# Loading the last expert's gate and up matrices as alternating halves

**Profiler page.** The page is one execution under the profiler, slowest core; times in us unless marked ns, Lnnn a source line. Parts: engine busy times, 40 slices in busy tenths (PEclk is TensorE's granted clock), DMA queues, the critical chain, the costliest instruction groups (busy, mean ns, idle before and its releaser), DMA issues. The chain is left out here.

```text
span 2228.7 us, 47727 instructions
## 1 busy us (share of the span) xinstructions
PE 1953.3 (88%) x18402; PEld 1360.5 (61%) x18403; DVE 887.6 (40%) x2055; ACT 651.0 (29%) x1249; POOL 233.8 (10%) x445
## 2 busy tenths in 40 slices
PE   6999999999897987887489999999997998967873
PEld 4777677788754544554267776777886555534441
DVE  4685565435521211121448755844454221211112
ACT  3346654233211111110234475432322111111110
POOL 2000000000011211221300000000000222211122
PEclk9999999999998998998789999999998999988996
DMA  9522122224699999999822221121355999999994
GB/s 278 200 81 76 38 76 76 76 76 159 275 389 424 420 425 421 421 425 422 289 66 76 76 76 61 69 98 54 136 219 209 391 422 424 421 421 424 422 422 157
DMA packets 129832, 540.12 MB, mean 242 GB/s; under 512 B 20608, under 2 KB 22848, under 8 KB 110640
## 3 DMA queue, kind: packets, MB, share of 16 engines
q1 hardware_dynamic: 110048, 497.06, 55.6%
q0 software_dynamic: 19456, 41.77, 5.5%
q10 hardware_dynamic: 240, 0.09, 0.0%
HBM read 512.92 MB, written 28.05 MB: 243 GB/s over the span
## 5 line engine op out<-in xcount | busy, mean ns | idle before, releaser
L851 PE MATMUL bank<-hT_r,ring_r 128*128 128x512 f32 x1632 | 535.6, 402 | 13.1 <-DVE ring_r L1260 7.5
L851 PEld LDWEIGHTS bank<-hT_r,ring_r 128*128 128x128 f32 x1632 | 310.7, 190 | 95.5 <-issue 29.7
L851 PE MATMUL bank<-X_r,ring_r 128*128 128x512 f32 x816 | 321.3, 394 | 0.0
L632 POOL DMA_DIRECT2D results_by_slot<-work x384 | 190.9, 497 | 896.3 <-ACT work L1158 842.1
L1494 DVE TENSOR_TENSOR PT<-PT,bank 128x128 f32<-128x128 f32 x96 | 27.6, 287 | 603.0 <-ACT PT L1154 603.0
L1260 DVE TENSOR_TENSOR ring_r<-ring,ring_r 128x1024 fp32r<-128x1024 f32 x166 | 201.6, 1222 | 135.0 <-ACT ring_r L1010 131.5
L896 PE MATMUL bank<-hn,PT 128*32 128x256 f32 x3136 | 192.1, 384 | 3.5 <-DVE PT L1458 3.5
L1010 ACT ACTIVATE ring_r<-ring 128x1024 fp32r<-128x1024 f32 x166 | 172.8, 1052 | 57.5 <-PE bank L851 35.4
L931 PE MATMUL bank<-mix,S 128*32 128x256 f32 x2176 | 144.2, 424 | 42.2 <-DMA mix<-in_w_up 42.2
L851 PEld LDWEIGHTS bank<-X_r,ring_r 128*128 128x128 f32 x816 | 155.5, 191 | 34.3 <-issue 3.9
L931 PE MATMUL bank<-ring,S 128*32 128x256 f32 x1984 | 127.6, 414 | 44.7 <-DMA ring<-in_w_up 40.1
(11 more groups left out here) (196 smaller groups left out, 2496.5 us busy)
## 6 DMA issues: line engine op xcount, KB each, us to landing
ring<-in_w_in SPq DMA_DIRECT2D x28, 2048.0 KB, 8.1
mix<-in_w_up SPq DMA_DIRECT2D x22, 2048.0 KB, 31.1
mix<-in_w_gate SPq DMA_DIRECT2D x22, 2048.0 KB, 27.1
ring<-in_w_up SPq DMA_DIRECT2D x22, 2048.0 KB, 29.5
ring<-in_w_gate SPq DMA_DIRECT2D x22, 2048.0 KB, 26.4
ring<-in_w_down SPq DMA_DIRECT2D x22, 2048.0 KB, 31.6
mix<-in_w_down SPq DMA_DIRECT2D x22, 2048.0 KB, 33.2
down<-in_w_down SPq DMA_DIRECT2D x20, 2048.0 KB, 31.9
```

The source lines that it names most:

```text
L632: pl.dma_start(ybuf[bass.ds(g * BLK, BLK), 256 * h:256 * (h + 1)], yrow[p][BLK * h:BLK * (h + 1), :]).then_inc(y_out[p], 16)
L851: ins = pe.matmul(ps[:, :], stationary, moving, start=first and j == 0, stop=last and j == 2)
```

**Starting point.**

- time, median of 3 runs: 2229.61 us (2229.02 to 2231.91)
- the profiled execution: 2230.33 us, its span 2228.7 us
- PE (matmul) busy: 1953.3 us, 88% of the span
- first gate and up products of expert 31, first layer: at 1068.85 us, 5.35 us long, PE idle 4.54 us before
- the same, second layer: at 2174.80 us, 5.35 us long, PE idle 4.88 us before
- granted TensorE clock, 2170.00 to 2174.80 us: 1.00
- granted TensorE clock, 2174.80 to 2178.40 us: 0.54
- granted TensorE clock, 2178.40 to 2180.20 us: 0.98
- DMA, 2165.00 to 2170.00 us: 425 GB/s
- DMA, 2174.80 to 2178.40 us: 382 GB/s

**Task.**

```python
def hier_moe(x, norm_g, w_rg, w_re, w_gate, w_up, w_down):
    h = rms_norm(x, norm_g).reshape(t, d)
    ...   # top-1 group, top-2 experts in it; tokens sorted by expert into blocks xb
    def expert_block(args):
        xblk, e = args
        return (jax.nn.silu(xblk @ w_gate[e]) * (xblk @ w_up[e])) @ w_down[e]
    yb = lax.map(expert_block, (xb, block_e)).reshape(buf, d)
    y = jax.ops.segment_sum(yb.astype(jnp.float32) * buf_w[:, None], buf_tok, num_segments=t)
    return x + y.reshape(bsz, s, d).astype(x.dtype)

for l in range(2):
    x = mixer_layer(x, ...)
    x = hier_moe(x, ...)
```

**Patch.** Only expert 31 is touched. Its gate and up matrices are loaded as four transfers in place of two, in the order first half of gate, first half of up, second half of gate, second half of up (a half is 4 of the 8 slices of the contraction). The first two count on a semaphore of their own, `first_half`, the other two on the semaphores of the whole matrices. TensorE waits for the first halves, does the 32 products of the first four slices, then waits for the second halves and does the other 32.

```diff
+        first_half = sem("first_half")
...
-                    expert_weights(l, e, p, 0)
-                    expert_weights(l, e, p, 1)
+                    if type(e) is int and e == NE - 1:
+                        for k in range(2):
+                            for which in range(2):
+                                src = (w_gate, w_up)[which][bass.ds(l, 1), bass.ds(e, 1)].rearrange(
+                                    "a b (q k) n -> q (a b k) n", q=P)
+                                sp.dma_start(slots[3 * p + which].rearrange("p (k n) -> p k n", n=F)[:, 4 * k:4 * k + 4, :],
+                                             src[:, 4 * k:4 * k + 4, :]).then_inc(w_arr[3 * p + which] if k else first_half, 16)
+                    else:
+                        expert_weights(l, e, p, 0)
+                        expert_weights(l, e, p, 1)
...
-                def expert(done, i, p):
+                def expert(done, i, p, last=False):
...
-                        arrived(3 * p)
-                        arrived(3 * p + 1)
+                        if last:
+                            pe.wait_ge(first_half, 32 * (l + 1))
+                        else:
+                            arrived(3 * p)
+                            arrived(3 * p + 1)
...
                         for k in range(KD):
+                            if last and k == KD // 2:
+                                arrived(3 * p)
+                                arrived(3 * p + 1)
                             for h in range(NQ):
...
-                    expert(slice(e, e + 1), e // SETS, e % SETS)
+                    expert(slice(e, e + 1), e // SETS, e % SETS, e == NE - 1)
```

**Effect.** Change in run time: -0.14%.

| | before | after |
|---|---|---|
| time, median of 20 runs each | 2231.74 us (2228.83 to 2234.63) | 2228.43 us (2224.35 to 2231.50) |
| ratio, with its 95% interval | | 0.9986 (0.9980 to 0.9992) |
| the profiled execution, its span | 2230.33 us, 2228.7 us | 2228.41 us, 2226.8 us |

The kernel became 0.14% faster, about 3.1 us (1.8 to 4.5 us by the interval); the medians differ by 3.3 us. The three runs that stand ahead of the prediction gave 2229.61 us for the kernel before; over 20 runs it is 2231.74 us, so that its times are better compared as ratios.

What follows compares the result with a forecast made beforehand. Weight transfers were taken to set the time around the last expert; starting 32 products early gains, over two layers, 2 to 3.8 us with the clock down or 5.4 us with it up: 2225.9 us, range 2223.5 to 2228.8.

Steps and rivals of the forecast that it cites:

- The first halves land as TensorE falls idle: Last expert's first block: first halves, 2 MB, land at 2169.84 us, PE idle from 2169.92; 32 products move into the wait.
- The second halves land no later: Last expert's gate and up: no fewer bytes move, so the second halves still land at about 2174.7 us.
- The way to a slower kernel: Four smaller transfers queue worse, second halves land some 5 us late, about 2.5 us lost a layer: 2234.5 us; chance 0.05.
- The clock falls in that wait: Between the last expert's first and second halves: a PE wait of some 3.0 us probably drops the clock again.
- What the slow stretch costs: Second 32 products at about 0.107 us take 3.4 us; gain 1.9 us a layer, less up to 1 us in the gather.
- When the down matrix binds: Last expert's down lands at 2179.97 us; its products, now at 2182.73, can move up by no more than 2.7 us.
- the case that the clock stays up: Second half takes 1.83 us, gain would be 3.5 us a layer, but down caps it: 5.4 us for two layers.
- The sum: Both layers' last experts: 2 to 3.8 us gained with the clock down, 5.4 us with it up; 2225.9 us predicted.

**Why the prediction was right in the sum, and which steps missed.**

**The main cause.** The kernel is faster because half of the last expert's gate and up products run while TensorE would wait for the other half. With the four half transfers kept, but all products held until everything had landed, the ratio was 1.0001 (0.9991 to 1.0011); with the products begun early it was 0.9986 (0.9980 to 0.9992), and 0.9976 (0.9966 to 0.9986) in a control with the last expert's two blocks written out. The first interval overlaps the second between 0.9991 and 0.9992 and lies clear of the third. The transfers by themselves show no gain.

**The first halves land as TensorE falls idle: right.** The step took their landing from that of the whole gate matrix, as many bytes. In the second layer they began after a wait of 0.22 us and took 1.93 us at the full clock.

**The second halves land no later: right within 0.4 us.** Counted from the landing of the last load ahead of expert 31's on the queue, they landed after 10.30 and 10.87 us, where up had landed whole after 10.11 and 10.52 us. The wait between the halves was 3.01 and 3.14 us, where 3.0 us had been worked out. The way to a slower kernel, four smaller transfers that land some 5 us late, was not taken: with the split transfers alone the ratio was 1.0001.

**The clock falls in that wait: right, but in part by luck.** The granted clock was 0.50, 1.2 GHz of 2.4 GHz, through the second halves of the second layer. The Trainium skill, in "TensorE: Matmul & The Clock Gate", section "HAM oscillation — how this bites in real kernels", describes a wait for DMA that throttles TensorE, so that the next products start cold; the trace agrees for this wait. The step had rested on the wait's length, and that alone doesn't decide: in the same execution the clock stayed at 1.00 behind a wait of 3.54 us at an earlier expert.

**What the slow stretch costs: right in three layers of four, too small in one (the two layers of the change and of the control).** The estimate was 3.4 us for the slow half and a gain of 1.9 us a layer, less up to 1 us where the slow stretch reaches into the gather. In the second layer the slow half took 3.64 us, the gather 3.18 us in place of 1.94 us, and from the first product behind the landing to the last down products 0.50 us were gained (15.42 us in place of 15.92 us). In the first layer the slow half took 3.35 us, and the gather was not slowed; part of the gain was lost there to the down matrix (next paragraph). In the control the slow halves took 3.23 and 2.96 us, and 2.10 and 1.73 us were gained.

**When the down matrix binds: right for the full clock, missed once for the slow one.** Its landing was counted only as a cap for the case that the clock stays up, from the 5.3 us that it had landed behind up before. In the first layer it landed 6.99 us behind the second halves, and the first down product waited 0.86 us for it with the clock down; 1.05 us were gained there, where 1.9 us had been forecast. This stands in one layer of one execution: in the other layer and in the control it landed 5.3 to 5.5 us behind, and no down product waited. What held it up is open. As a cap for the full clock the step was right: with 40 filling products, whose output nobody reads, in the wait between the halves the second halves took 1.93 us, and the down products waited 0.74 and 0.62 us for their matrix. Then the two layers together gained 5.3 us behind the landing, where 5.4 us had been worked out.

**The sum: right, the time itself in part by luck.** Forecast were 3.7 us (2229.61 to 2225.9), between 2 to 3.8 us for a fallen clock and 5.4 us for a full one; measured are 3.1 us (1.8 to 4.5 us). The time itself, 2228.43 us, lies near the upper edge of the range of 2223.5 to 2228.8 us, since the kernel before took 2231.74 us in the longer series; from there a gain under 2.9 us would have fallen outside. Of the 3.1 us the one profiled execution shows 1.55 us at the last expert's products; a single execution can't give the mean, since the work behind the first layer's experts, from the last down products to the next layer's first projection product, took from 36.5 to 39.5 us in the eight traces, and the clock differs from execution to execution as well.

**What stays open.** With filling products the total was 0.9975, in the control without them 0.9976: what the fallen clock still costs the changed kernel is shown at the products (1.5 us by these two traces) and not in the total. Whether writing the blocks out gains anything of its own is open too. The clock was measured with whole transfers: with 64 filling products in the wait for the whole matrices, and nothing split, the 64 products took 3.66 us in place of 5.35 us, and the ratio was 0.9981 (0.9972 to 0.9989); the last expert's blocks were written out in that run as well.

**What to carry to other kernels.**

Where a chain waits for the last of several transfers, letting the work begin with the first part takes that part's time off the chain, and the wait that remains decides at which clock the rest runs: price the rest at both clocks, and look for the transfer that binds next. For an effect of a microsecond or two, run the transfers' new form without the early start as a control, and compare medians, since one profiled execution of each kernel can show half the gain. An experiment that fills a wait must be sized from the trace's own count: there a float32 product of the program is two.

**What the runs showed of the hardware.**

**A wait's length alone doesn't tell whether the clock falls.** In the kernel after, first products of two earlier experts, timeline of TensorE:

```profile
778.25 5.35 PE L946 MATMUL bank<-ring,S 128*32 128x256 f32 x64 [2.39 <-DMA ring<-in_w_up]
...
2126.32 3.66 PE L946 MATMUL bank<-mix,S 128*32 128x256 f32 x64 [3.54 <-DMA mix<-in_w_up]
```

After 2.39 us the 64 products ran slowly, at a mean granted clock of 0.68, after 3.54 us at the full clock, 1.00. In the kernel before, the 64 products had run fast behind a wait of 2.19 us and slowly behind one of 2.75 us, and the prediction took a wait of 3.0 us for one that probably drops the clock; in these traces a wait's length sets no such border. The same happens far from the change, in the second layer's mixer. First the kernel before, then the kernel after, the same products:

```profile
1357.73 3.75 PE L751 MATMUL bank<-mix 128*128 128x512 f32 x4 [3.41 <-DVE mix L1397]
```

```profile
1358.36 1.96 PE L760 MATMUL bank<-mix 128*128 128x512 f32 x4 [3.39 <-DVE mix L1412]
```

The waits are 3.41 and 3.39 us, the products 3.75 and 1.96 us, at granted clocks of 0.50 and 1.00: 1.8 us between the two profiled executions, in code that the change doesn't touch.

**A gather that GpSimd issues while VectorE adds takes longer, by nearly the rest of that addition.** Behind the experts GpSimd issues eight gathers while VectorE adds what has arrived to X. The timeline of the control with the blocks written out, first layer:

```profile
1099.55 0.93 POOL L658 DMA_INDIRECT mix<-results_by_slot,dest  x1 [0.31 <-issue]
1099.61 4.05 DVE L1212 SCALAR_TENSOR_TENSOR X<-mix,small,X 128x1024 f32<-128x1024 f32 x3 [1.17 <-DMA mix<-results_by_slot,dest]
```

The same in the run with 80 filling products between the halves:

```profile
1099.56 1.28 DVE L1221 SCALAR_TENSOR_TENSOR X<-mix,small,X 128x1024 f32<-128x1024 f32 x1 [0.92 <-DMA mix<-results_by_slot,dest]
1099.75 1.90 POOL L658 DMA_INDIRECT mix<-results_by_slot,dest  x1 [0.30 <-issue]
```

Begun 0.06 us ahead of the addition the gather's issue took 0.93 us, begun 0.19 us behind it, 1.09 us before its end, 1.90 us. In the kernel after, four more such issues in the first layer began 0.42, 0.66, 0.82 and 1.06 us before the end of the addition then running, and took 1.23, 1.47, 1.64 and 1.88 us; the four issues there that began ahead of the first addition took 0.94 to 1.01 us. The next layer's first projection product began at 1121.22 us in the control and at 1123.70 us in the other run, 36.73 and 39.47 us after the last block's down products (1084.49 and 1084.23 us). It fits the Trainium skill, "GPSIMD Engine Reference", section "Specifications", which states that GpSimd shares its SBUF interfaces with VectorE and contends with instructions that have two SBUF inputs, as this addition has. No run here took the two apart, so that it is a reading of the traces and not shown.
